# A transformer layer for context and denoising requests: 768 tokens per core behind k and v, and 1280 up to them

### What is the reference?

```python
def _layer(x, cond, s0_f, s0_b, n_rows, p):
    mod = (jax.nn.silu(cond) @ p['ada_w'] + p['ada_b']).reshape(cond.shape[0], 1, N_ADA, D_MODEL)
...
    x = x + 0.5 * g1 * _swiglu(_modulate(_rmsnorm(x, p['norm_ffn1']), sh1, sc1), ...)
    mix, s_f, s_b = _mixer(_modulate(_rmsnorm(x, p['norm_mix']), sh2, sc2), s0_f, s0_b, n_rows, p)
    x = x + g2 * mix
    x = x + 0.5 * g3 * _swiglu(_modulate(_rmsnorm(x, p['norm_ffn2']), sh3, sc3), ...)
    return x, s_f, s_b

def _mixer(u, s0_f, s0_b, n_rows, p):
    proj = u @ p['w_in']          # bg, cg, xa, q, k, v, z, ga, gb and the rows of beta and decay
...
    y_a = (bg * _conv_rows(cg * xa, p['conv_w'], n_rows)) @ p['conv_out_w']
    qkv = jax.nn.silu(_conv_rows(qkv, p['dn_conv_w'], n_rows))
...
    o_f, s_f = _gated_delta_chunked(q, k, v, g[0], beta[0], s0_f)
    o_b, s_b = _gated_delta_chunked(jnp.flip(q, 2), jnp.flip(k, 2), jnp.flip(v, 2), ...)
    o = (o_f + jnp.flip(o_b, 2))
...
    y_b = o.reshape(b, t, D_DN).astype(u.dtype) @ p['dn_out_w']
    mix = (jax.nn.sigmoid(ga) * y_a + jax.nn.sigmoid(gb) * y_b) @ p['w_o']
    return mix, s_f, s_b
```

### What does the change do?

Four cores take half a sample and one prompt each, the other four take three prompts each. Of a sample, the core also computes the other half up to k and v, since its backward state must pass through it; two cores see their tokens turned round, so that the half that is theirs is always the first. The tokens are three segments: p (256), s (512) and o (512, the other half, idle in the cores of three prompts). The first FFN, k and v run on 1280 tokens, all that follows on 768. The scan has 8 steps in each direction as before; outputs are added up in PSUM over the steps of four, and the other half has none. The 16 merge tiles are 6 of one direction and 10 of the other. Segment s of x is loaded ahead of the ada chunks, p and o behind them. Three of the eight chunks of the first down weights come through the ring.

```diff
-T = 1024
+T = 1280
+TF = 768
+TO = 512
...
+ALONE = 4
+SPAN = {"p": slice(0, 256), "s": slice(256, 768), "o": slice(768, 1280)}
+WIDE = {"p": 256, "s": 512, "o": 512}
+SEGS = ("spo", "sp")
+UNITS = [[(seg, ft) for seg in SEGS[l] for ft in range(n)] + [(seg, ft) for ft in range(n, NFT) for seg in SEGS[l]] for l, n in ((0, ALONE), (1, 3))]
...
+        FWD = [0, 1, 7, 6, 2, 3, 4, 5]
+        BWD = [15, 14, 13, 12, 11, 10, 9, 8]
+        PARTS = ((0, 6, 0), (6, 8, 1), (8, 16, 1))
...
         def half_of(name):
             n = int(name[1])
-            return slice(n * 512, n * 512 + 512), slice(n * 4, n * 4 + 4)
+            return slice(n * 384, n * 384 + 384)
...
+            def gu_unit(l, n):
+                seg, ft = UNITS[l][n]
...
+                ps = gu_pair(l, n)
+                for m in range(2):
+                    for c in range(8):
...
+                        i = e.matmul(ps[:, m * 512:m * 512 + WIDE[seg]], lhsT=r[:, o:o + 128], rhs=u_of(c, seg), start=(c == 0), stop=(c == 7))
...
+            for n in range(len(UNITS[0])):
+                gu_unit(0, n)
+                if n == ALONE - 2:
+                    for j in range(NT):
+                        norm_sum(0, "p", j)
+                elif n == 2 * ALONE - 2:
+                    for j in range(NT):
+                        norm_sum(0, "o", j)
...
+            for i in range(24):
                 q.wait_ge(*loaded(("qkv", i // 4)))
+                qkv_unit(i, "f")
...
+                if i >= 8:
+                    qkv_unit(i, "o")
...
+                for d in range(1 if n < 4 else 2):
+                    s = (FWD, BWD)[d][n]
+                    c = 128 * tile_of(s) - (0 if n < 4 else 256)
+                    opens = n % 4 == 0 and d == 0
+                    if n not in (0, 2):
+                        e.matmul(bank(6)[:, c:c + 128], lhsT=state(h, d, n), rhs=qd[b][:, s * 128:(s + 1) * 128], start=opens, stop=False, skip_group_check=True)
+                        opens = False
+                    i = e.matmul(bank(6)[:, c:c + 128], lhsT=vnew[:, d, :], rhs=Am[b][:, s, :], start=opens, stop=n % 4 >= 2, skip_group_check=True)
...
+                    for s0, s1, k in lane_parts(d):
+                        n = s1 - s0
+                        o = (s0 % 8) * 64
+                        i = e.activation(out=blocks(dst[:, s0:s1, :], b, 1 - k if turned else k), in_=ps[:, o:o + n * 64].rearrange("p (t n b) -> p t n b", t=n, b=b), func=AF.Identity)
...
-                if n >= 4:
-                    q.wait_ge(*sc_o.at((h, n)))
-                    if n == 4:
-                        q.wait_ge(*o_act.at((h, 3)))
-                    acc = pair_of(oacc, n)
-                    e.tensor_tensor(out=acc, in0=acc, in1=bank(6)[:, 0:256].rearrange("p (t n) -> p t n", t=2), op=ALU.add).then_inc(*o_dve.up((h, n)))
...
+            x_part("s")
+            q.wait_ge(*w_in_slot[3].at(3))
+            x_part("p")
+            q.wait_ge(*loaded(("gu", 0, 0)))
+            x_part("o")
```

More of the change, by code:

```diff
@@ L155, in build_nc @@
[L155 to L166, removed]
@@ L176, in build_nc @@
[L176 to L183, removed]
@@ L195, in colv, with tiles @@
[L195 to L199, removed]
+        def tiles(a):
+            return a.rearrange("p (t n) -> p t n", n=128)
+        kq = [carve(2048) for _ in range(H)]
+        vtok = [carve(1280) for _ in range(H)]
+        zc = carve(8 * TF).rearrange("p (j t) -> p j t", j=8)
+        Dx = [carve(1024, F32) for _ in range(2)]
@@ new lines, in build_nc @@
+        ktok = carve(1280)
+        zs = carve(1280)
+        stackL, stackR = carve(1280), carve(1280)
+        fr = {"y": carve(1280)[0:96, :], "a": rstd[:, TF:T].bitcast(BF16)[0:96, 0:TF]}
+        zero = carve(128)
+        vnew = carve(256).rearrange("p (d n) -> p d n", d=2)
+        So32 = [carve(512, F32).rearrange("p (d n) -> p d n", d=2), So32b[:]]
+        Sbf = [arena[:, 42240 + 256 * i:42496 + 256 * i].rearrange("p (d n) -> p d n", d=2) for i in range(2)]
+        s0h = [arena[:, 42752 + 256 * i:43008 + 256 * i].rearrange("p (d n) -> p d n", d=2) for i in range(2)]
@@ new lines, in build_nc @@
+        Am = [tiles(carve(1536, home="x")) for _ in range(2)]
+        qd = [carve(1536, home="x") for _ in range(2)]
+        kd = [tiles(carve(2048, home="x")) for _ in range(2)]
+        wT = tiles(carve(2048, home="x"))
+        Yh, Rm, RT, Mh = (tiles(carve(2048, home="x")) for _ in range(4))
+        BEK, uv = tiles(carve(2048, home="u")), tiles(carve(2048, home="u"))
+        mi = [kq[j][:, 1280:2048] for j in range(NT)]
+        rows32 = zc.rearrange("p j t -> p (j t)").bitcast(F32)
+        fs = arena[:, 32768:34688].rearrange("p (t n) -> p t n", t=10)
@@ L312, in build_nc @@
         add_ada(0, 4)
[L313 to L318, removed]
-        for n in range(6):
-            add_chunk(("qkv", n), w_qkv[n], 4096, (pa_mm, 4 * n + 3))
+        add_gu(0, 0, 4)
+        for n in range(6):
+            add_gu(0, 4 + n, 5 + n)
+            add_ada(4 + n, 5 + n)
+        add_gu(0, 10, 11)
+        for j in range(5, 8):
+            add_chunk(("dn", j), w_down[0][j], 2816, (dn_mm, (0, j, "o")))
+        for n in range(6):
+            add_chunk(("qkv", n), w_qkv[n], 4096, (pa_mm, (4 * n + 3, "o" if n > 1 else "f")))
             if n == 0:
@@ L376, in norm_sum @@
[L376 to L385, removed]
@@ L387, in dense, with ada @@
-            def dense(ps, lhs, rhs, n):
-                for half in range(2):
+            def ada(g):
+                q.wait_ge(*loaded(("ada", g)))
+                r = slot(("ada", g))
+                for t4 in range(4):
+                    col = g * 4 + t4
+                    for c in range(8):
+                        i = e.matmul(bank(7)[:, 2 * col:2 * col + 2], lhsT=r[:, c * 512 + t4 * 128:c * 512 + (t4 + 1) * 128], rhs=scb[:, c, :],
+                                     start=(c == 0), stop=(c == 7))
+                i.then_inc(*ada_mm.up(g))
@@ new lines, in norm_sum, with span_mm @@
+            def norm_sum(k, seg, j):
+                q.wait_ge(*nsq.at((k, j, seg)))
+                if j == 0 and seg == "o":
+                    q.wait_ge(*rln.at((k, "s")))
+                if j == 0 and k == 1 and seg == "p":
+                    q.wait_ge(*mod_done.at(9))
+                c = SPAN[seg]
+                e.matmul(sum_bank(k, seg)[:, 0:WIDE[seg]], lhsT=onesb, rhs=scrb[j % 2][:, c], start=(j == 0), stop=(j == 7)).then_inc(*nmm.up((k, j, seg)))
+            def span_mm(ps, lhs, rhs, n):
+                for o, w in ((0, 512), (512, 256)):
@@ L399, in gu_half @@
+            def gu_unit(l, n):
+                seg, ft = UNITS[l][n]
                 q.wait_ge(*loaded(("gu", l, ft // 2)))
-                r = slot(("gu", l, ft // 2))
-                for c in range(8):
-                    if n == 0:
-                        q.wait_ge(*(u_odd if l == 0 and c % 2 else u_done).at((2 * l, c, half)))
-                    o = (m * 8 + c) * 256 + (ft % 2) * 128
-                    i = e.matmul(ps, lhsT=r[:, o:o + 128], rhs=uT[:, c, half * 512:(half + 1) * 512], start=(c == 0), stop=(c == 7))
@@ L427, in half_sum @@
-            def half_sum(k, m):
-                half, j = m // 8, m % 8
-                q.wait_ge(*nsq.at((k, j, half)))
-                e.matmul(bank(6 + half), lhsT=onesb, rhs=scrb[j % 2][:, half * 512:(half + 1) * 512], start=(j == 0), stop=(j == 7)).then_inc(*nmm.up((k, j, half)))
-            def half_sums(k, m):
-                for n in ([6, 7] if m == 8 else [] if m in (0, 1, 9) else [m - 2]):
-                    half_sum(k, n)
-            def down(l, k):
-                for m in range(16):
-                    half, j = m // 8, m % 8
-                    q.wait_ge(*ld_dn[j].at(l))
+                if n >= 3:
+                    before = UNITS[l][n - 3]
+                    q.wait_ge(*hm.at((l, before[1], before[0])))
+                elif l:
+                    q.wait_ge(*xup.at((1, 3 + 2 * n, "p")))
@@ new lines, in gu_unit @@
+                r = slot(("gu", l, ft // 2))
+                ps = gu_pair(l, n)
+                for m in range(2):
+                    for c in range(8):
+                        if ft == 0 and m == 0:
+                            q.wait_ge(*(u_odd if l == 0 and seg == "s" and c % 2 else u_done).at((2 * l, c, seg)))
+                        o = (m * 8 + c) * 256 + (ft % 2) * 128
+                        i = e.matmul(ps[:, m * 512:m * 512 + WIDE[seg]], lhsT=r[:, o:o + 128], rhs=u_of(c, seg), start=(c == 0), stop=(c == 7))
+                    i.then_inc(*(u_mm if m else g_mm).up((l, ft, seg)))
@@ L441, in down @@
+            def down(l, k):
+                segs = SEGS[l]
+                last = len(UNITS[l])
+                for m in range(8 * len(segs)):
+                    seg, j = segs[m // 8], m % 8
+                    if l == 0 and j >= 5:
+                        q.wait_ge(*loaded(("dn", j)))
+                        w = slot(("dn", j))
+                    else:
```

(165 more changed lines are left out.)

1166 lines of the change are left out of this document (587 added, 579 removed).

### What did one profiled run look like?

The page is one execution under the profiler, slowest core; times in us unless marked ns, Lnnn a source line. Parts: engine busy times, 40 slices in busy tenths (PEclk is TensorE's granted clock), DMA queues, the critical chain, the costliest instruction groups (busy, mean ns, idle before and its releaser), DMA issues.

```text
span 1192.6 us, 22016 instructions; the slowest of 8 cores (1183.6 to 1192.6 us)
## 1 busy us (share of the span) xinstructions
PE 1051.2 (88%) x8134; PEld 542.5 (45%) x8134; DVE 602.8 (51%) x1055; ACT 509.7 (43%) x727; POOL 101.0 (8%) x210
## 2 busy tenths in 40 slices
PE   1399999999989678979898888889899999999996
PEld 0144444444444354636464555546444444444442
DVE  5511112113778586768687878787547522111123
ACT  3411111123798775657575665666410631111121
POOL 2010000000000111112020201111000000000000
PEclk9999999999989889899898989898999999999999
DMA  8998796442340135050514325140857367730002
GB/s 193 161 167 143 131 166 117 74 88 108 70 73 17 16 65 93 13 102 16 98 38 78 58 57 94 23 81 14 144 128 174 54 120 134 136 71 1 1 36 106
DMA packets 31879, 103.06 MB, mean 86 GB/s; under 512 B 5984, under 2 KB 15712, under 8 KB 24224
## 3 DMA queue, kind: packets, MB, share of 16 engines
q0 software_dynamic: 15840, 79.90, 39.0%
q1 hardware_dynamic: 15936, 21.76, 5.5%
HBM read 168.57 MB, written 12.58 MB: 152 GB/s over the span
## 4 chain that ended last, share of the span: by engine, by line
PE 69%; DVE 10%; ACT 8%; issue 7%; DMA 4%; SPq 1%; DVEq 0%; ACTq 0%; POOL 0%; POOLq 0%
PE ps L405 25%; PE ps L447 13%; PE ps L581 11%; PE ps L390 3%; PE ps L761 2%; PE ps L807 2%; DMA t_ring<-w_ada 2%; DMA t_xT<-xT 2%; PE ps L640 2%; PE ps L630 1%; PE ps L648 1%; PE ps L481 1%; ACT t_arena L1007 1%; DVE t_scr L1256 1%; DVE t_arena L1320 1%
## 5 line engine op out<-in xcount | busy, mean ns | idle before, releaser
L405 PE MATMUL ps<-t_uT,t_ring 128*128 128x512 bf16 x1408 | 307.6, 382 | 5.3 <-ACT t_uT L865 4.8
L405 PEld LDWEIGHTS ps<-t_uT,t_ring 128*128 128x128 bf16 x1408 | 138.3, 98 | 173.1 <-issue 9.8
L581 PE MATMUL ps<-t_uT,t_ring 128*128 128x512 bf16 x736 | 189.1, 403 | 22.0 <-ACT t_xT L977 12.4
L1177 DVE TENSOR_TENSOR t_arena<-t_scrb,ps 128x1024 bf16<-128x1024 bf16 x38 | 46.4, 1221 | 218.4 <-PE ps L405 218.4
L447 PE MATMUL ps<-t_arena 128*128 128x512 bf16 x704 | 156.3, 379 | 0.0
L878 ACT ACTIVATE t_scrb<-ps 128x1024 bf16<-128x1024 f32 x38 | 38.9, 1024 | 222.5 <-PE ps L405 222.5
L581 PEld LDWEIGHTS ps<-t_uT,t_ring 128*128 128x128 bf16 x736 | 69.9, 102 | 103.6 <-issue 44.6
L825 ACT ACTIVATE t_scrb<-t_xT 128x512 bf16<-128x512 f32 x64 | 39.4, 628 | 180.9 <-DVE t_xT L1131 156.8
L447 PEld LDWEIGHTS ps<-t_arena 128*128 128x128 bf16 x704 | 68.8, 98 | 82.5
L1131 DVE SCALAR_TENSOR_TENSOR t_xT<-ps,t_modx,t_xT 128x512 f32<-128x512 f32 x48 | 36.0, 750 | 137.9 <-PE ps L447 124.7
L481 PE MATMUL ps<-t_uT,t_ring 128*128 128x512 bf16 x384 | 89.7, 387 | 1.2 <-ACT t_uT L838 0.9
(11 more groups left out here) (220 smaller groups left out, 1413.8 us busy)
## 6 DMA issues: line engine op xcount, KB each, us to landing
t_ring<-w_gu POOLq DMA_DIRECT2D x22, 1024.0 KB, 10.0
t_ring<-w_ada POOLq DMA_DIRECT2D x17, 1024.0 KB, 12.4
t_arena<-w_down POOLq DMA_DIRECT2D x16, 704.0 KB, 13.2
t_ring<-w_cxab POOLq DMA_DIRECT2D x8, 1024.0 KB, 16.8
t_ring<-w_qkv POOLq DMA_DIRECT2D x6, 1024.0 KB, 8.3
t_xT<-xT SPq DMA_DIRECT2D x8, 512.0 KB, 17.6
x_s<-t_xT SPq DMA_DIRECT2D x8, 512.0 KB, 2.7
t_ring<-w_zg POOLq DMA_DIRECT2D x8, 512.0 KB, 6.7
```

Source lines behind the costliest of these rows:

```text
L405: i = e.matmul(ps, lhsT=r[:, o:o + 128], rhs=uT[:, c, half * 512:(half + 1) * 512], start=(c == 0), stop=(c == 7))
L581: m_ = e.matmul(b, lhsT=r[:, part * 1024 + c * 128:part * 1024 + (c + 1) * 128], rhs=uT[:, c, cols], start=(c == 0), stop=(c == 7))
L1177: e.tensor_tensor(out=hT[:, ft, :], in0=scrb[ft % 2][:], in1=gu_pair(2 * ft + 1)[:], op=ALU.mult).then_inc(*hm.up((l, ft)))
```

### What were the times without the change?

| what | profiled execution |
|---|---|
| span of the slowest core | 1192.6 us |
| median of the timed runs | 1193.36 us |
| TensorE matmul busy | 1051.2 us (88%) |
| VectorE, ScalarE busy | 602.8 us (51%), 509.7 us (43%) |
| granted TensorE clock, 50 to 280 us and 950 to 1170 us | 1.00 |
| granted TensorE clock, 420 to 820 us | 0.93 |
| conv_out, dn_out, w_o products (L390, L761, L807) | 28.9, 27.9, 29.9 us |
| first matmul of the gate on | 57.70 us |

### Did it help?

The kernel now needs 1.1% more time.

The changed kernel takes 1206.66 us (median of 5 runs) against 1193.36 us: the ratio is 1.0111, 95% interval 1.0096 to 1.0126, so it is slower by 1.1%. The forecast was 1140 us. Some executions, before and after, had two or four cores at a lower clock and took up to 13% longer, so where a median holds such runs the ratio is what counts, or a comparison of cores that kept their clock.

What follows compares the result with a forecast made beforehand. TensorE was taken to bound the kernel, so its columns were counted by stage: 0 + 4 + 10 - 43 - 22 - 10 + 11 - 3 = -53 us, from 1193.4 to 1140 us, range 1113 to 1168.

Steps and rivals of the forecast that it cites:

- the norms inside the first FFN: First FFN: square sums, table changes and eight scaled tiles of the other two segments stall TensorE for about 11 us.
- q, k and v with the first head: The q, k and v products grow by a twelfth, +10 us over the stage; about +6 with the first head.
- 5.5 would reach the head's period: Heads: TensorE is spared 8 us per head, 5.5 shorten the 54.60 us period, 43 us over the heads.
- the 10 us saved by loading 2 MB less ahead: Start: 2 MB of x instead of 4 stand ahead of the modulation weights, so about 10 us go.
- the FFNs cancel: Both FFNs: the first grows to 1280 tokens, +58 us, the second shrinks to 768, -58 us.
- products of 256 columns lose little: FFNs: a third of the weight tiles meet only 256 columns; those short matmuls lose 4 us.
- the tail: Tail: its three products, each like the 29.9 us of L807, lose a quarter, -22 us.
- the end: End of the kernel: it works on 256 columns instead of 512, -3 us.
- The way to a slower kernel that the forecast named: Heads bound by the merge chain through VectorE and ScalarE: period 54.6 us or 2 more, about 1215 us; slower 0.05.
- Its other half: Same slower case: the q, k and v stage and the inner norms cost 40 us instead of 21.

### Why was the prediction wrong?

The forecast was 1140 us with a range of 1113 to 1168 and a chance of 0.94 for faster; measured were 1206.66 us, 66.7 us more. The work was counted nearly right. The waits that the new order makes were not: one in the heads, worth 27.4 us, is the main cause; the norms inside the first FFN and late x together cost some 29 us where 11 were put down; and q, k and v with the first head came out 16 us above the forecast.

**Main cause: a bank in the heads.** The forecast said that of some 8 us of TensorE's work saved per head, 5.5 would reach the head's period. The period shrank by 2.3, from 54.5 to 52.1 us. The transposes of k, one PSUM fill of 8 tiles before, became two fills with 10 tiles. The fills share two banks, so the next projection now waits until ScalarE, behind the output norm of the head before, has emptied the first: up to 3.84 us idle per head (24.0 us over seven heads), and eight products at 2.72 instead of 1.46 us behind it. With the second half of the transposes moved behind three later fills the changed kernel took 1179.3 us, 27.4 us less, and the period was 48.3 us: 6.2 below the old one, a little more than forecast. With nothing but that split, the old kernel became 1.9% slower (about 1218 us against 1193.4 to 1195). Without this wait the changed kernel is 1.3% faster than the old one. It is the largest single term, though not the only one that turns the sign: without the norms below it is faster too, by 0.8%. The step that failed reads "of the 8 us per head that TensorE is spared, I expect 5.5 to reach the period": it looked for the wait in the merges, and the wait sat at the head's start, where the new kernel has three fills in a row (two halves of the transposes, then the projection) on two banks.

**Second: the norms inside the first FFN.** The forecast gave them 11 us. Leaving out just the squares, sums and roots of the two later segments gave 20.8 us (1185.8 us), though the scaled tiles, which the forecast's 11 held too, were still made. A segment of 512 tokens needs eight squares that take turns with their sums at 1.24 us a pair, then a table load (1.28 us), two passes, another table load, and scaled tiles at 1.67 us for two products; meanwhile TensorE has one short unit of its own. The direction was right. The term was mis-sized by 8 us or more: with x on time and the wait in the heads gone, the squares, sums and roots were still worth some 19 us.

**Third: x arrives late behind the weights.** The forecast took the 10 us saved by loading 2 MB less ahead as free, and did come close on it: the first product was 8.9 us earlier. It did not ask when the rest of x would land, and so put this at nothing. While GpSimd's queue had weight chunks under way, the queue of x got 9% of the DMA engines' time (50 to 65 us); the second segment was complete at 73 us and TensorE was idle for 11 us in its sums. Issuing all of x earlier changed 0.7 us, no more than the noise. Holding two weight chunks back until x had landed gave 9.1 us (1197.6 us).

The second and third sit in the same 60 us but overlap little. The 234.6 us of gate and up of the first FFN hold about 195.8 us of products (5/4 of 156.6) and 38.8 us of stalls, slow clock and the sums themselves. With the sums left out and x on time 25 us of these went; what stays is mainly the wait for the first chunk of gate weights (5.1 us) and for the scaled tiles (5.3 us).

**Fourth, from the trace alone:** q, k and v and the first head grew by 21.7 us and not by 6. TensorE was busy for 11.3 us more and idle for 10.4 us more. The transposes of v and of the decay rows, which wait for ScalarE's copies, stood for 14.7 us instead of 7.9. No run took this apart, and the cause stays open.

What held: the FFNs cancel up to the stalls (down +16.8 us, second FFN -55.7 against -56 forecast), products of 256 columns lose little (the second FFN took 175.7 us, three quarters of the old 231.4 are 173.6), the tail gave 20.7 of 22 us, the end 2.9 of 3. The way to a slower kernel that the forecast named, heads bound by the chain of the merges with a time of 1215 us, came near in time but was not the cause: the same merges run at 48.3 us per head once the bank is free. Its other half, that q, k and v and the inner norms cost 40 us instead of 21, did come about, and the forecast gave it little weight.

### What carries over to other kernels?

When a tile that filled one PSUM bank grows past it, list the fills in issue order against the banks and ask of each what its emptying engine does just before: one more fill shifts every later one to the other bank. Work that is moved out of a start that waits for loads needs cover where it lands: add up how long its chain takes from engine to engine, and how many microseconds of products TensorE has beside it. Its bytes must also be ahead of the other queue's prefetch; here an early issue alone did not get them there, and holding the prefetch did. A sum of busy times finds what work a change saves and none of these waits.

### What did the runs show of the hardware?

- A wait of 3.8 us cost more than itself: the eight products behind it ran at the lower clock (2.72 us, against 1.46 us at full clock). Such a stall per head and its aftermath cost 27.4 us over the kernel, of which the waits are 24.0 less the 1.9 that stay. The page "TensorE: Matmul & The Clock Gate" of the Trainium skill, section "Wait — 56ns, not 53.3ns?", gives 426.7 ns from start to start for 512 columns on the cold array and 215.7 on the warm one; the trace agrees, with weight loads 0.43 us apart at 51 us and 218 ns per product later.
- Transfers of x issued at once behind the first ones took up to 57.6 us to land instead of 28.3, and landed no earlier. From 50 to 65 us two queues moved 327 and 328 packets, of 7.2 and 0.9 KB, and so had 91.9% and 9.1% of the engines' time.
